# Eight FFN2 weight blocks issued by ScalarE between the state products, and the gate bias in one stacked product

**Profile.** One profiled execution on the slowest core, in us unless ns is written; L12 is line 12 of the kernel. 1 busy time (PEld: TensorE's weight loads), 2 busy tenths in 40 slices (PEclk: granted clock), 3 DMA queues, 4 the chain that ended last, 5 costly groups with the idle time before them and its releaser, 6 DMA issues.

```text
span 1032.4 us, 12690 instructions; the slowest of 8 cores (1023.9 to 1032.4 us)
## 1 busy us (share of the span) xinstructions
PE 997.8 (97%) x4666; PEld 806.2 (78%) x4666; DVE 747.2 (72%) x782; ACT 444.0 (43%) x690; POOL 590.3 (57%) x402
## 2 busy tenths in 40 slices
PE   4899999999999999999999999999999979999998
PEld 3678788888888888888888888778899847636887
DVE  4987768585959778685859588889949343456997
ACT  6543132424333342424333343554645156426775
POOL 2677387887877877878878878678404022000000
PEclk8999999999999999999999999999999888999999
DMA  7332021121111121121211111312364086689992
GB/s 248 121 124 82 0 77 47 41 82 41 63 62 41 49 74 42 48 75 41 83 41 62 62 42 52 143 41 66 99 211 162 28 297 250 239 292 332 338 326 120
DMA packets 33072, 119.84 MB, mean 116 GB/s; under 512 B 3681, under 2 KB 3938, under 8 KB 32882
## 3 DMA queue, kind: packets, MB, share of 16 engines
q1 hardware_dynamic: 32832, 118.87, 34.7%
q10 hardware_dynamic: 178, 0.15, 0.1%
HBM read 118.48 MB, written 0.52 MB: 115 GB/s over the span
## 4 chain that ended last, share of the span: by engine, by line
PE 87%; DVE 5%; DMA 3%; issue 2%; POOL 1%; ACT 1%; SPq 0%; ACTq 0%; DVEq 0%; POOLq 0%
PE pair L972 12%; PE pair L973 12%; PE pair L974 12%; PE pair L925 7%; PE pair L927 7%; PE pair L926 7%; PE pair L1055 6%; PE pair L1056 6%; PE pair L1054 6%; DMA raw<-in_weights 3%; PE pair L1198 3%; PE pair L1418 2%; PE pair L1443 1%; PE pair L1308 1%; PE pair L1152 1%
## 5 line engine op out<-in xcount | busy, mean ns | idle before, releaser
L972 PE MATMUL pair<-hs_hi,unit_his 128*128 128x512 f32 x616 | 243.5, 395 | 8.7 <-DVE hs_lo L1942 3.7
L973 PE MATMUL pair<-hs_lo,unit_his 128*128 128x512 f32 x616 | 242.0, 393 | 0.0
L974 PE MATMUL pair<-hs_hi,unit_los 128*128 128x512 f32 x616 | 242.0, 393 | 0.0
L1885 DVE SCALAR_TENSOR_TENSOR x<-pair,x 128x1024 f32<-128x1024 f32 x126 | 154.3, 1224 | 15.5
L749 POOL TENSOR_TENSOR unit_los<-raw,unit_his 128x512 fp32r<-128x512 f32 x101 | 140.5, 1393 | 33.8 <-ACT unit_his L745 33.0
L972 PEld LDWEIGHTS pair<-hs_hi,unit_his 128*128 128x128 f32 x616 | 116.9, 190 | 36.9 <-DVE hs_lo L1942 5.7
L974 PEld LDWEIGHTS pair<-hs_hi,unit_los 128*128 128x128 f32 x616 | 117.0, 190 | 24.6
L973 PEld LDWEIGHTS pair<-hs_lo,unit_his 128*128 128x128 f32 x616 | 117.0, 190 | 23.9
L745 ACT ACTIVATE unit_his<-raw 128x512 fp32r<-128x512 f32 x101 | 63.5, 631 | 93.8 <-PE pair L974 75.3
L749 POOL TENSOR_TENSOR unit_los<-keep,unit_his 128x512 fp32r<-128x512 f32 x60 | 91.2, 1520 | 21.6 <-ACT unit_his L745 21.6
L745 ACT ACTIVATE unit_his<-keep 128x512 fp32r<-128x512 f32 x60 | 38.1, 635 | 150.8 <-POOL keep L734 82.5
(11 more groups left out here) (489 smaller groups left out, 2014.3 us busy)
## 6 DMA issues: line engine op xcount, KB each, us to landing
raw<-in_weights SPq DMA_DIRECT2D x207, 512.0 KB, 5.2
x<-in_xrows SPq DMA_DIRECT2D x8, 512.0 KB, 12.4
x<-in_xT SPq DMA_DIRECT2D x8, 512.0 KB, 9.8
memx<-in_memT SPq DMA_DIRECT2D x1, 1024.0 KB, 5.7
out_x<-y_out SPq DMA_DIRECT2D x2, 256.0 KB, 2.0
cst<-in_constants SPq DMA_DIRECT2D x1, 257.0 KB
cols<-in_columns SPq DMA_DIRECT2D x1, 98.0 KB, 2.9
pt_mx<-in_pos ACTq DMA_DIRECT2D x1, 96.0 KB
```

The lines of the kernel that those rows point to most:

```text
L972: pe.matmul(dst, hi[:, w], hs_hi[:, i, k, :], start=k == 0 and i not in CHAINED, stop=False, skip_group_check=True)
L973: pe.matmul(dst, hi[:, w], hs_lo[:, i, k, :], start=False, stop=False, skip_group_check=True)
L974: return pe.matmul(dst, lo[:, w], hs_hi[:, i, k, :], start=False, stop=k == 3, skip_group_check=True)
L1885: dve.scalar_tensor_tensor(xs, pair[b][:, :].rearrange("p (d t) -> p d t", d=2), -0.5 if i == P7 else 0.5, xs, ALU.mult, ALU.add).then_inc ...
```

**Old kernel.**

| | us |
|---|---|
| three runs | 1034.43, 1110.65, 1035.38 (median 1035.38) |
| the profiled execution, as a run | 1034.18 |
| its span, slowest core (core 1) | 1032.4 |
| spans of cores 0 to 7 | 1025.3, 1032.4, 1023.9, 1031.8, 1024.4, 1029.1, 1026.9, 1030.8 |
| busy of core 1: PE, PEld, DVE, ACT, POOL | 997.8, 806.2, 747.2, 444.0, 590.3 |
| traffic, slices 774 to 800, 800 to 826, 826 to 852 | 162, 28, 297 GB/s |

**Reference program.**

```python
x = x + 0.5 * swiglu(rms_norm(x, ffn1_norm), ffn1_w_in, ffn1_w_out)
h = rms_norm(x, mix_norm)
(m_q, m_k, m_v, m_i, m_f, m_o, s_q, s_k, s_v, c_q, gate_pre) = split(h @ w_in)
y_a = sigmoid(m_o) * rms_norm(mlstm(conv(m_q), conv(m_k), m_v, m_i, m_f))
y_b = swa_sinks(s_q, s_k, s_v, sinks)          # window of 128, with sinks
y_c = mem_attention(c_q, c_k, c_v)             # 256 memory tokens
g_a, g_b, g_c = split(sigmoid(gate_pre + b_gate), 3)
merged = g_a * (y_a @ w_br_ml) + g_b * (y_b @ w_br_sw) + g_c * (y_c @ w_br_mx)
x = x + merged @ w_out
x = x + 0.5 * swiglu(rms_norm(x, ffn2_norm), ffn2_w_in, ffn2_w_out)
```

**Modification.** Eight FFN2 blocks (`AHEAD_OF_GATES`) leave SP's order. ScalarE issues them: two behind the second state rounding, two behind the third, four behind the fourth, each time with the wait that the rounding just had. `EARLY` now names only the places of blocks nine to thirteen, behind gate blocks 5, 7, 12 and 20 and behind the third block of the output projection. `load(n)` loses the wait on line 827.

`sel` and `bg` have 38 rows instead of 6: rows 0 to 5 and rows 32 to 37 hold the same, the rest is zero. ScalarE rounds all 38 rows into `sel_r` and `bg_r`, VectorE then overwrites rows 32 to 37 of `bg_r` with the remainders, and one product per gate group takes both. An unused tile of 2 KB keeps the places of raw4 to raw11.

```diff
-EARLY = (1, 3, 5, 7, 9, 11, 13, 15, 17, 19, 20, 22, 38)
+AHEAD_OF_GATES = range(B_FFN2, B_FFN2 + RAWS_OWN)
+EARLY = (5, 7, 12, 20, 38)
 for _j, _after in enumerate(EARLY):
-    LOAD_ORDER.insert(LOAD_ORDER.index(B_GATE + _after) + 1, B_FFN2 + _j)
-LOAD_ORDER += range(B_FFN2 + len(EARLY), NB)
+    LOAD_ORDER.insert(LOAD_ORDER.index(B_GATE + _after) + 1, AHEAD_OF_GATES.stop + _j)
+LOAD_ORDER += range(AHEAD_OF_GATES.stop + len(EARLY), NB)
...
-        sel_r = sb("sel_r", [NGATE, NGATE * P], F32R)[:, :]
-        bg_hi, bg_lo = (sb(n, [NGATE, HT], F32R)[:, :] for n in ("bg_hi", "bg_lo"))
+        sel_r = sb("sel_r", [BIAS_ROWS, NGATE * P], F32R)[:, :]
+        bg_r = sb("bg_r", [BIAS_ROWS, HT], F32R)[:, :]
+        sb("bg_r_edge", [P, HT])
...
-                elif n >= B_FFN2:
-
-                    sp.wait_ge(block_done, B_V + 4)
-                    sp.wait_ge(h_own_ready, 1)
...
-                for part in (bg_hi, bg_lo):
-                    pe.matmul(dst, sel_r[:, g * P:(g + 1) * P], part, start=part is bg_hi, stop=False)
+                pe.matmul(dst, sel_r[:, g * P:(g + 1) * P], bg_r, start=True, stop=False)
...
+            def load_ahead(j):
+
+                act.wait_ge(state_full, j + 1)
+                for n in AHEAD_OF_GATES[2 * j - 2:2 * j if j < 3 else RAWS_OWN]:
+                    act.dma_start(raw_of(n)[:, :], wts[FIRST + n]).then_inc(raw_loaded[raw_slot(n)], 16)
...
             round_state(1)
+            load_ahead(1)
...
             round_state(2)
+            load_ahead(2)
             round_state(3)
+            load_ahead(3)
             act.activation(sel_r, sel[:, 0:NGATE * P], ACT.Copy).then_inc(own_hi, 1)
-            act.activation(bg_hi, bg[:, :], ACT.Copy).then_inc(own_hi, 1)
+            act.activation(bg_r, bg[:, :], ACT.Copy).then_inc(own_hi, 1)
...
-            dve.tensor_tensor(bg_lo, bg[:, :], bg_hi, ALU.subtract).then_inc(own_scaled, 1)
+            dve.tensor_tensor(bg_r[BIAS_AT:BIAS_ROWS, :], bg[BIAS_AT:BIAS_ROWS, :], bg_r[BIAS_AT:BIAS_ROWS, :], ALU.subtract).then_inc(own_scaled, 1)
```

More of the change, by code:

```diff
@@ L49 @@
 EPS = 1e-6
+BIAS_AT = 32
+BIAS_ROWS = BIAS_AT + NGATE
 SCRATCH = 1024
@@ L262 @@
 LOAD_ORDER = [*range(B_OUT + 8)]
-EARLY = (1, 3, 5, 7, 9, 11, 13, 15, 17, 19, 20, 22, 38)
+AHEAD_OF_GATES = range(B_FFN2, B_FFN2 + RAWS_OWN)
+EARLY = (5, 7, 12, 20, 38)
 for _j, _after in enumerate(EARLY):
-    LOAD_ORDER.insert(LOAD_ORDER.index(B_GATE + _after) + 1, B_FFN2 + _j)
-LOAD_ORDER += range(B_FFN2 + len(EARLY), NB)
-assert sorted(LOAD_ORDER) == [*range(NB)]
+    LOAD_ORDER.insert(LOAD_ORDER.index(B_GATE + _after) + 1, AHEAD_OF_GATES.stop + _j)
+LOAD_ORDER += range(AHEAD_OF_GATES.stop + len(EARLY), NB)
+assert sorted([*LOAD_ORDER, *AHEAD_OF_GATES]) == [*range(NB)]
 HI_COUNT = {}
@@ L430, in build @@
         r2, sb = era("right")
-        sel = sb("sel", [NGATE, 8 * P])
-        bg = sb("bg", [NGATE, HT])
+        sel = sb("sel", [BIAS_ROWS, 8 * P])
+        bg = sb("bg", [BIAS_ROWS, HT])
         negrow = sb("negrow", [1, 2 * P])
@@ L2390, in _, with twice @@
                 dve.scalar_tensor_tensor(y_out[:, half(t)], bank[6 + t], 0.5, x_tok[:, half(t)], ALU.mult, ALU.add).then_inc(y_ready, 1)
+def twice(rows):
+    out = np.zeros((BIAS_ROWS, rows.shape[1]), np.float32)
+    out[0:NGATE] = out[BIAS_AT:] = rows
+    return out
 def constants():
@@ L2410, in constants @@
         s[h, 6 * P + h * 64:6 * P + (h + 1) * 64] = 1.0
-    return c, s
+    return c, twice(s)
 def weight_stream(w):
@@ L2526 @@
         "selectors": sel,
-        "gate_bias": np.ascontiguousarray(one["b_gate"].reshape(NGATE, HT)),
+        "gate_bias": twice(one["b_gate"].reshape(NGATE, HT)),
     }
```

**Forecast.** TensorE, busy 97%, was taken as the bound, standing 5.9 us because SP's queue waited for the end of V. Gains of 8.9 + 1.7 = 10.6 us off 1035.38 gave 1024.8 us; range 1017 to 1031.5, with 0.50 on 1021.5 to 1027.5.

**Effect.** Faster: a run takes 0.65% less time than it did.

| | before | after |
|---|---|---|
| median of 14 runs, us | 1035.20 | 1029.02 |
| profiled execution, as a run, us | 1034.18 | 1026.01 |
| span of its slowest core, us | 1032.4 (core 1) | 1024.2 (core 6) |
| mean of the eight spans, us | 1028.0 | 1021.2 |

The ratio after to before is 0.9935 (95% interval 0.9922 to 0.9949): 0.65%, some 6.7 us. I had forecast 10.6 us. The time lies in the range of 1017 to 1031.5 us and within 2% of no change, as forecast. It is 4 us above the predicted 1024.8, and outside the 1021.5 to 1027.5 us to which I had given 0.50.

What follows compares the result with a forecast made beforehand.

Steps and rivals of the forecast that it cites:

- The first gate group: Gate group 0: 9.0 us between bias products, as TensorE no longer waits for the third gate block; 8.9 us gained.
- Only moved: Rival on the early FFN2 loads: a second issuer brings no bandwidth, only bias and issue time gained; 1031 us, chance 0.06.
- The new covers: Later gate blocks 2.4 to 3 us early where tight; window's probabilities 0.7 us early, losing at most 0.57.
- I take no new wait: Gate groups and softmax pieces: TensorE waits for nothing new after the change; cost zero.
- The wider loads: 38-row selector and bias loads near 760: taken to cost zero; worst bound 10 us reaching TensorE.
- a pause in the products of 759 to 782: Sign of being wrong: TensorE's products pause beside the selector and bias loads; no size given.
- The second reading of that paragraph: Selector and bias loads: 38 rows run on two engines, up to 4.7 us on TensorE; total gain 5.9 us.
- the narrow loads hold the blocks near 760: Rival: selector and bias loads delay weight blocks 1 to 5 us, with a half-clock stretch; 1026 to 1031 us, chance 0.12.
- The bias: Gate groups: one bias product instead of two, 0.34 us for each of five more groups; 1.7 us gained.
- The half-clock stretches: Between gate groups 0 and 1: the half-clock stretch behind the wait for the third gate block goes.
- More than forecast: Rival: one or both half-clock stretches at 850.4 to 857.2 and near 877 go; 1018 to 1022 us, chance 0.15.
- the prediction's 21 GB/s for one engine: Selector and bias loads: one engine moves 1/16 of 335 GB/s; all on one engine would take 11.1 us.

Runs made afterwards that it cites:

- E2: Kernel before with only the eight FFN2 blocks moved to ScalarE and SP's new order, 6-row selectors and bias; mean span 1019.0 us, 8.2 shorter than before.
- E8: Full change with 48-row selectors and bias, but SP issues all thirteen early FFN2 blocks behind the V stage; mean span 1021.5 us, 6.0 shorter than before.
- E1: Kernel before with only the 38-row selectors and bias and one bias product per gate group; mean span 1029.2 us, 2.0 longer than before.
- E7: Full change with 48-row selectors and bias, but SP issues the eight early FFN2 blocks too; mean span 1018.4 us, 9.1 shorter than before.
- E3: Full change with selectors and bias padded from 38 to 48 rows of transfer; mean span 1018.2 us, 9.1 shorter than the kernel before.
- E10: Full change with the 38-row selector and bias loads issued behind the first state rounding; mean span 1018.0 us, 10.1 shorter than the kernel before.
- E5: Full change with selectors and bias padded to 48 rows, run once more; mean span 1018.6 us, 8.9 shorter than the kernel before, ratio 0.9951.
- E12: Full change with late 38-row selector and bias loads, run once more; mean span 1017.3 us, 10.7 shorter than the kernel before, ratio 0.9893.

**Why the prediction was right, and which steps missed.**

**The first gate group: right.** 9.0 us from bias product to bias product was forecast, 9.04 measured in core 6 and in every other core of the profile. The forecast gain, 8.9 us, was core 1's; the mean is 8.4. E2 and E8 show that the wait for the end of V at the head of SP's order was the cause, and E1 that it stays without the new order. "Only moved" (0.06), and with it the result that I had worked out from the Trainium skill's DMA: Bandwidth & Descriptors, Issuing engines are not separate DMA queues, did not come about; its premise held, as E7 shows that the issuing engine brought nothing, but the gain was from order, not from bandwidth.

**The new covers: right for the gate blocks, missed for the window's probabilities.** TensorE waits for no gate block. But "I take no new wait" failed for the softmax piece with the shallowest cover: six of the eight cores wait for the window's probabilities, 0.8 us in the mean over all eight, where it was 0.1 before. The 0.7 us of cover in the earlier trace rows stood right behind a half-clock stretch of TensorE, 850.4 to 857.2. In the profile after, the three cores without such a stretch between 830 and 860 wait 1.4 to 2.0 us, the three with one of 3.4 us wait 0.2 to 0.9, and the two with one of 10.2 us do not wait. Before, every core had such a stretch, and the one core with a wait had the shortest, 3.4 us. So the cover seems to have been there because TensorE was slow, and to have gone with the stretch; no run was made to test this alone. E8 shows that the piece is also sensitive to the traffic: with the eight blocks among the gate loads, the wait grows to 3.7 us.

**The wider loads: the step that failed.** I took zero, "because both queues move packets at the same time, so that a block need not wait for the whole load". Measured: 2.9 us of own wait in the median, 2.3 to 3.9 over the cores, and the stage behind starts 3.0 us later. It is the sign that the prediction itself named for being wrong, a pause in the products of 759 to 782. The blocks did have to wait: they landed some 4 us later than before, in front of a cover of 0.9 us. The reading that fits is that a block on all 16 engines is late if two of them are busy with another load. E3 bears it out, as more bytes on 16 engines let the blocks land nearly as before, and E10, as the wait goes when the same narrow loads stand away from blocks that are wanted at once. No trace here shows the engines one by one. The second reading of that paragraph, by the Trainium skill (DMA: Bandwidth & Descriptors, Why a DMA increments its semaphore by 16 and not by 1, which is where the rule stands), said two engines for 38 rows and up to 4.7 us on TensorE. The packet counts agree for 38, 41 and 48 rows (2, 1 and 16 completions), and the rival that I gave 0.12, "the narrow loads hold the blocks near 760", with 1026 to 1031 us, is what came; the half-clock stretch that it named came in three of the eight cores, 3.4 us each between 765 and 774. The rows shown before held 6 and 128 rows and could not tell 38 apart by themselves; but a load whose spread was unknown, in front of a cover of 0.9 us, deserved more than 0.12.

**The bias: right in kind, too large.** The forecast was 0.34 us for each group, from the start-to-start distance of the pair. Behind the pair of the earlier trace rows came

```profile
840.32 0.50 PE L925 MATMUL pair<-unit_his,o_hi 128*128 128x512 f32 x1
```

In the timeline after, the bias of group 0 takes from 822.54 to 822.97, 0.43 us, and that of group 1 from 831.58 to 832.00; before, the pair and the first product behind it started at 839.66, 840.00 and 840.32, so the pair took 0.66. One product less gives 0.23 us, and six give 1.4 instead of 2.0. The bias product that stayed has the longer distance of the two: 0.43 us to the next start, where the first of the pair had 0.34. E2, with the pair, had 9.3 us in group 0 against 9.0. That groups 1 to 5 gained 1.5 us, near the 1.7 of the forecast, is partly luck: five products give 1.2, TensorE spent less time at half clock from group 1 on (6.0 us instead of 8.5 in the mean over the cores, worth some 1.3), and the wait for the window's probabilities took 0.6 back.

**The half-clock stretches.** The one between groups 0 and 1 went with the wait, as forecast. In core 6 another of 10.2 us begins at 841.4 under the window's scores, in core 1 none is there between 820 and 860. These differ from core to core in every run of one kernel (between 130 and 1010 us core 5 of E5 had none, core 7 three, of 6.8, 6.8 and 10.2 us), and in the profile after the slowest core has one where the fastest has none. Between 800 and 1000 us, core 1's stretches add up to 23.8 us before and 3.4 after, core 6's to 13.6 and 17.0. That this is why core 1 gained 15.6 us, while the slowest core went from 1032.4 to 1024.2 us, fits these rows, but no run tested it. "More than forecast" did not come in the slowest core.

**Sum.** 8.4 of the first group, 1.5 of the others and 0.2 of the state stage, less 3.0 of the later start and 0.3 in the projections, whose cause stays open, make 6.8 us in the mean of the profiled cores, and the timed ratio gives 6.7. Without the wider loads' wait it would be 10 us: E10 and E12 measured 10.1 and 10.7. The 335 GB/s behind the prediction's 21 GB/s for one engine is the rate in the profile's slices between 930 and 980 (332 and 338); the mean of the last stage in the earlier trace rows is 275.

**What to carry to other kernels.**

In an in-order queue of transfers, the price of an early load is the wait ahead of it, paid by every load behind: put it behind those that are due first, or give it a wait that ends sooner. When a small load grows in rows, count the engines it runs on, and put a narrow one where nothing beside it is wanted soon. A cover read behind a half-clock stretch may be gone once the stretch is. Two edits of one change may have opposite signs, and each has to be run alone.

**What I had not expected of the hardware.**

- A load's engines depended on its number of rows, by the completions in queue 10: 1 row one, 6 rows six, 38 rows two, 41 rows one, 48 and 128 rows sixteen. From 38 to 41 rows, 8% more bytes, the gain over the kernel before fell from 6.5 to 2.7 us.
- Two transfers of 152 and 76 KB on two engines let the weight blocks beside them land some 4 us later and cost TensorE 3 us, though the bytes are less than half of one weight block.
- One bias product less saved 0.23 us, not the 0.34 us between the starts of the pair.
